# Stick-breaking attention: VectorE makes both maxima of each of the two old steps, then clips the two new ones

## The chip, the cores and the metric

One Trainium2 chip, one core. The number is the device time of the whole program in microseconds (us), from the first to the last thing it does; less is better. Several runs of each kernel are timed, and one more execution is profiled.

## What is computed

Two transformer blocks over 512 tokens of width 1024. The change lies in the stick-breaking attention of the second block (12 heads of 64 features). Cut to what matters:

```python
z = jnp.einsum("bhtd,bhsd->bhts", qb, kb) * scale
causal = s_idx < t_idx
log_not = jnp.where(causal, jax.nn.log_sigmoid(-z), 0.0)
tail = lax.cumsum(log_not, axis=3, reverse=True) - log_not
log_a = jax.nn.log_sigmoid(z) + tail
a = jnp.where(causal, jnp.exp(log_a), 0.0)
outs.append(jnp.einsum("bhts,bhsd->bhtd", a, vb))
```

So each weight is the exponential of its score minus sums of softplus(z) over the later keys.

## The kernel before

Almost all of the program is matrix products on TensorE (PE) with weights that stream in from memory: each 128x128 block is multiplied three times in float32 parts (lines 1155 to 1157), ScalarE (ACT) and GpSimd (POOL) make the rounded weights and their remainders (lines 631 and 533). One stage is different: the stick-breaking attention, which stands between the projections of the second block ("kv") and its output product ("outB"). All five engines run hand-written instruction lists there and meet at semaphores.

The work of that stage is cut into 48 **steps**: a step is one head and one block of 128 keys, and its tiles are 128 keys by 128, 256, 384 or 512 queries. Steps go in **pairs** (two heads, same width): pair p holds steps 2p (called a) and 2p+1 (called b). Four pairs, of widths 128, 256, 384 and 512, make one **round** for two heads; six rounds make 24 pairs, 0 to 23. One step goes through these instructions, named here by what they do:

- TensorE: **scores** (L1471) and the causal mask on top (L1475); they wait until the weights of the pair three earlier have been read out of the same PSUM bank (one of six).
- VectorE (DVE): **clip** (L2025), min(z, 40), from PSUM into a buffer E (named PT for the 128-wide and 384-wide pairs and TMP for the 256-wide and 512-wide ones).
- ScalarE: **exp** (L955) and **ln** of 1+E (L959), both in place in E.
- VectorE: **soft** (L2035), max(E, z) in float32 into a tile of PB or LT, and **round** (L2049), the same maximum rounded into XH. Both wait for ln.
- GpSimd: **low** (L573), the remainder of soft and round, into XL; it waits for round.
- TensorE: **tail** (L1487), which adds the negative sums of XH and XL of this and the earlier key blocks to the scores (2, 4, 6 or 8 matmuls a step); it waits for low.
- ScalarE: **weights** (L1096), exp of the sum; waits for tail. TensorE: **values** (L1499), waits for weights.

No engine overtakes within its list. TensorE's list for pair p is: scores of p, tails of p-2, values of p-3. ScalarE's is written as follows (LAG_T is 4 steps, two pairs), so for pair p: weights-a of p-2, exp-a of p, weights-b of p-2, ln-a, exp-b, ln-b of p.

```python
for t in range(SB_AHEAD, n + LAG_T, 2):
    sb_weights(t - LAG_T)
    if t < n:
        sb_exp_ln(t, lambda: sb_weights(t + 1 - LAG_T))
        sb_exp_ln(t + 1)
```

GpSimd makes the lows in order of steps, with two weight remainders (L533) between pair 3 and pair 4. VectorE's list comes from sb_step (below): for pair p clip-a of p, round-a of p-1, soft-b of p-1, clip-b of p, round-b of p-1, soft-a of p. Once per round it also copies a finished output of two heads out of PSUM (sb_take, L2018). The first two pairs (SB_AHEAD is 4 steps) are begun during the last unit of "kv"; lines 2076 and 2285 call sb_step.

Of the kernel before, what the change touches and what calls it, by code (L numbers as in the profile page):

```python
# [263 lines left out]
SB_AHEAD = 4  # L264
LAG_V = 6
# [3 lines left out]
def program(nc, xT, memT, wstream, small, consts, constsb, out):  # L269
# [4 lines left out]
    with ctx:  # L274
# [167 lines left out]
        def sb_cols(t, width):  # L442

            at = (t // 8 % 2) * (P, 2 * P, 0, 0)[t % 8 // 2]
            return slice(at, at + width)

        SBSTEPS = [(2 * c + r, j) for c in range(6) for j in range(NT - 1, -1, -1) for r in range(2)]
# [24 lines left out]
        def flip_bank(x):  # L472

            own = x["kind"] in ("vs", "vw") or (x["kind"] == "sv" and x["j"] >= 4)
            return x["bank"] if own else 4 + x["f"] % 2
# [1303 lines left out]
        def _(dve):  # L1779
# [195 lines left out]
            def low_b(kv):  # L1975
                dve.wait_ge(b_hi, kv + 1)
                dve.tensor_tensor(BHL[:, :, 2 * NCMP:4 * NCMP], BTL, BHL[:, :, 0:2 * NCMP].bitcast(F),
                                  ALU.subtract).then_inc(b_ready, 1)
# [37 lines left out]
            def sb_take(c):  # L2016
                dve.wait_ge(sb_pv, 8 * (c + 1))
                dve.tensor_copy(W[:, c, :], PS[:, 6 + c % 2, :]).then_inc(sb_o, 1)  # L2018

            def sb_clip_(t):  # L2020
                w = S - SBSTEPS[t][1] * P
                dve.wait_ge(sb_qk, t + 1)
                if t >= 4:
                    dve.wait_ge(sb_hi, t - 3)
                dve.tensor_scalar(ESLOT[t % 4][:, 0:w], PS[:, t % SBANKS, 0:w], SPW, None,  # L2025
                                  ALU.min).then_inc(sb_clip, 1)

            def sb_soft(t):

                w = S - SBSTEPS[t][1] * P  # L2030
                dve.wait_ge(sb_ln, t + 1)
                if t >= 4:
                    dve.wait_ge(sb_lo, t - 3)
                lt = LSLOT[t % 4]
                dve.tensor_tensor(lt[:, 0:w], ESLOT[t % 4][:, 0:w], PS[:, t % SBANKS, 0:w],  # L2035
                                  ALU.max).then_inc(sb_l, 1)

            def sb_round(t):

                w = S - SBSTEPS[t][1] * P  # L2040
                dve.wait_ge(sb_ln, t + 1)
                if t < KC - 1:
                    dve.wait_ge(xh_used, (KC - 1) * XH_USERS.index("kv") + t + 1)
                elif t == KC - 1:
                    dve.wait_ge(unit_done, U0["kv"] + len(JOBS["kv"]))
                c = t // 8 - (t % 8 < 4)
                if c > 0:
                    dve.wait_ge(sb_tri, 8 * c - 1 + t % 2)
                dve.tensor_tensor(XH[:, t % 8, sb_cols(t, w)], ESLOT[t % 4][:, 0:w], PS[:, t % SBANKS, 0:w],  # L2049
                                  ALU.max).then_inc(sb_hi, 1)  # L2050

            def sb_step(t):

                if t < len(SBSTEPS):
                    sb_clip_(t)
                if 2 <= t <= len(SBSTEPS) + 1:
                    sb_round(t - 2)
                if t % 8 == 3 and 0 <= t // 8 - 2 < 5:
                    sb_take(t // 8 - 2)
                if 1 <= t <= len(SBSTEPS):  # L2060
                    sb_soft(t - 1)

            def project(part, norm):

                dve.wait_ge(rstd_ready, NIDX[norm] + 1)
                jobs = JOBS[part]
                rs = RSTD[:, :]
                events = EVENTS["mix1"][0]
                for i, x in enumerate(jobs + [dict(kind="end")]):
                    kind, j = x["kind"], x.get("j")  # L2070
                    last = i == len(jobs) - 1
                    if last:
                        next_input(part, False)
                    if last and part == "kv":
                        for t in range(SB_AHEAD):
                            sb_step(t)
                    if part == "proj1" and kind == "dk" and j == 0:
                        low_b(0)
                    if part == "proj1" and (kind, j) == ("nq", 3):
                        maxima(events[0]["members"])  # L2080
                        maxima(events[1]["members"])
                        scales(events[0]["members"])
                        maxima(events[2]["members"])
                        scales(events[1]["members"])
                    if kind == "vs":
                        maxima(events[4]["members"])
                        scales(events[3]["members"])
                    if kind == "vw":
                        maxima(events[5]["members"])
                        scales(events[4]["members"])  # L2090
                        maxima(events[6]["members"])
                        scales(events[5]["members"])
                    if "t" in x:
                        dve.wait_ge(unit_done, x["u"] + 1)
                        bank = PS[:, x["bank"], :]
                        if "f" in x and x["f"] >= 2:
                            past = FLIPS[x["f"] - 2]
                            dve.wait_ge(roped if past["kind"] in ROTARY else flipped, past["c"])
                        if kind in ROTARY and x["clear"]:
                            dve.wait_ge(turned, x["clear"])  # L2100
                        if kind in ("cg", "cu", "cb"):
                            conv_take(x, bank)
                        elif kind in ("dq", "nq"):
                            dve.scalar_tensor_tensor(PS[:, flip_bank(x), :], bank, QSCALE, rs,
                                                     ALU.mult, ALU.mult).then_inc(taken, 1)
                        elif kind in ROTARY:
                            dve.tensor_tensor(PS[:, flip_bank(x), :], rs, bank, ALU.mult).then_inc(taken, 1)
                        elif kind == "gl":
                            dve.tensor_tensor(SQ[0:2 * NGATE, x["f"] % 2, :], rs[0:2 * NGATE, :],
                                              PS[0:2 * NGATE, x["bank"], :], ALU.mult).then_inc(taken, 1)  # L2110
                        elif "f" in x:
                            dve.tensor_tensor(SQ[:, x["f"] % 2, :], rs, bank, ALU.mult).then_inc(taken, 1)
                        elif kind in ("qa", "qb"):
                            dve.scalar_tensor_tensor(W[:, j + (6 if kind == "qa" else 0), :], bank, QSCALE, rs,
                                                     ALU.mult, ALU.mult).then_inc(taken, 1)
                        else:
                            dst = {"kc": lambda: W[:, 20, :],
                                   "vc": lambda: W[:, 21, :], "sk": lambda: W[:, 8 + j, :]}[kind]()
                            dve.tensor_tensor(dst, rs, bank, ALU.mult).then_inc(taken, 1)

                    if last:
                        next_input(part, True)
                    event = mem_event(part, x.get("slot"))
                    if event is not None:
                        mem_maxima(MEM_BESIDE[part], event)
                    if kind in ("cu", "cb") and (kind, j) != ("cu", 5):
                        conv(x)
                    if event is not None:
                        mem_scales(MEM_BESIDE[part], event)
                    if (kind, j) == ("nq", 3):  # L2130
                        maxima(events[3]["members"])
                        scales(events[2]["members"])
                    if kind in ROTARY:
                        dve.wait_ge(taken, x["t"] + 1)
                        rope(x)
                    if kind == "dv" and j == 3:
                        build_b(0)
                    if kind == "kw":
                        build_b(1)
                    if kind == "dq" and j == 0:  # L2140
                        low_b(1)
# [139 lines left out]
            add_y("down2", "projB", "mixB")  # L2281
            project("projB", "mixB")
            project("kv", "mixB")
            for t in range(SB_AHEAD, len(SBSTEPS) + LAG_V + 3):
                sb_step(t)
            low_o("outB", OUT_ORDER["outB"][0:4])
            sb_take(5)
            low_o("outB", OUT_ORDER["outB"][4:8])
# [168 lines left out]
```

## Time and profile before

| what | us |
|---|---|
| median of 3 runs | 2240.08 (2238.7 to 2245.74) |
| the profiled execution, its own time | 2237.91 |
| its span, first to last instruction | 2236.1 |
| TensorE busy in the span | 2205.2 |
| VectorE busy | 927.3 |
| ScalarE busy | 835.5 |
| GpSimd busy | 961.9 |

The page of the profile gives busy times over the span; in it TensorE is busy nearly all the time, as an average over all stages. The rows further down come from the trace: where an engine's rows show "[idle before <-releaser]", the engine stood still for so long before that row, and the name is what it waited for.

### The profile page before, as it was taken

Reading aid. Unit: us, or ns where it says so; the run is one execution under the profiler, and the core shown is the slowest. Engines: PE = TensorE matmul, PEld = TensorE weight load, DVE = VectorE, ACT = ScalarE, POOL = GpSimd, SP = SyncE. Lnnn points to the kernel's source line nnn. Section 1 sums busy time; section 2 is a strip of 40 time slices with the busy share of each in tenths; the row PEclk is TensorE's granted clock in tenths of the full one; section 3 lists DMA queues with packets and bytes.
Section 4 is the critical chain, followed back from the end, with each engine's and each line's share of the span. In section 5 each row is a group of like instructions: output and inputs, shape, how many; then the busy total and the mean of one; then the engine's idle time right before and its main releaser. Section 6 shows DMA issues by size and latency. Waiting matters only on the chain.

```text
span 2236.1 us, 28152 instructions
## 1 busy us (share of the span) xinstructions
PE 2205.2 (99%) x10358; PEld 1756.0 (79%) x10359; DVE 927.3 (41%) x1334; ACT 835.5 (37%) x1407; POOL 961.9 (43%) x440
## 2 busy tenths in 40 slices
PE   9999999999999999999999999999999899999998
PEld 7888888885567888888878888888877568888887
DVE  4111346568764211244763411134552754111344
ACT  5222326435864322224632422222443654222323
POOL 5444444561005544444534444444343544444444
PEclk9999999999999999999999999999999999999999
DMA  5222332441002323223322222222222002322222
GB/s 193 94 94 98 107 114 94 132 151 38 1 1 76 113 100 104 97 94 113 112 77 94 88 101 94 94 94 95 93 95 76 20 25 91 111 94 94 94 94 75
DMA packets 30812, 202.64 MB, mean 91 GB/s; under 512 B 3600, under 2 KB 4496, under 8 KB 7056
## 3 DMA queue, kind: packets, MB, share of 16 engines
q1 hardware_dynamic: 29520, 198.07, 25.7%
q10 hardware_dynamic: 1216, 3.54, 0.5%
q8 instruction: 49, 0.80, 0.1%
q14 instruction: 27, 0.22, 0.0%
HBM read 198.45 MB, written 2.10 MB: 90 GB/s over the span
## 4 chain that ended last, share of the span: by engine, by line
PE 90%; DVE 5%; POOL 2%; issue 1%; ACT 1%; DMA 0%; SPq 0%; DVEq 0%; POOLq 0%; ACTq 0%
PE PS L1155 28%; PE PS L1157 27%; PE PS L1156 27%; PE PS L1644 1%; PE PS L1598 1%; PE PS L1680 1%; PE PS L1487 1%; DVE NMAX L2148 1%; POOL WL L533 1%; DVE PS L1920 0%; PE PS L1291 0%; DVE XL L1792 0%; PE PS L1471 0%; POOL XL L573 0%; POOL X L565 0%
## 5 line engine op out<-in xcount | busy, mean ns | idle before, releaser
L533 POOL TENSOR_TENSOR WL<-RAW,WH 128x1024 fp32r<-128x1024 f32 x365 | 895.0, 2456 | 1197.7 <-ACT WH L631 1197.5
L1155 PE MATMUL PS<-XH,WH 128*128 128x512 f32 (+1 forms) x2173 | 845.2, 389 | 2.0 <-DVE XL L1792 0.7
L1157 PE MATMUL PS<-XH,WL 128*128 128x512 f32 (+1 forms) x2173 | 837.9, 386 | 0.0
L1156 PE MATMUL PS<-XL,WH 128*128 128x512 f32 (+1 forms) x2173 | 837.3, 385 | 0.0
L631 ACT ACTIVATE WH<-RAW 128x1024 fp32r<-128x1024 f32 x365 | 385.0, 1060 | 1172.7 <-PE PS L1157 1134.9
L1155 PEld LDWEIGHTS PS<-XH,WH 128*128 128x128 f32 x2173 | 408.2, 188 | 89.9 <-issue 5.3
L1157 PEld LDWEIGHTS PS<-XH,WL 128*128 128x128 f32 x2173 | 408.1, 188 | 82.7
L1156 PEld LDWEIGHTS PS<-XL,WH 128*128 128x128 f32 x2173 | 408.4, 188 | 81.7 <-issue 1.7
L1155 PE MATMUL PS<-HHL,WH 128*128 128x512 f32 (+1 forms) x679 | 262.8, 387 | 0.0
L1157 PE MATMUL PS<-HHL,WL 128*128 128x512 f32 (+1 forms) x679 | 262.7, 387 | 0.0
L1156 PE MATMUL PS<-HHL,WH 128*128 128x512 f32 (+1 forms) x679 | 262.6, 387 | 0.0
L1853 DVE TENSOR_TENSOR HHL<-WORK,HHL 128x512 fp32r<-128x512 f32 x60 | 141.0, 2349 | 185.0 <-ACT HHL L824 172.7
L1826 DVE TENSOR_TENSOR Y<-RSTD,PS 128x512 f32<-128x512 f32 x88 | 60.5, 687 | 376.5 <-PE PS L1157 376.5
L1824 DVE TENSOR_TENSOR TMP<-RSTD,PS 128x512 f32<-128x512 f32 x88 | 60.5, 688 | 301.1 <-PE PS L1157 290.0
L1155 PEld LDWEIGHTS PS<-HHL,WH 128*128 128x128 f32 x679 | 127.5, 188 | 26.0
L1157 PEld LDWEIGHTS PS<-HHL,WL 128*128 128x128 f32 x679 | 127.5, 188 | 26.0
L1156 PEld LDWEIGHTS PS<-HHL,WH 128*128 128x128 f32 x679 | 127.5, 188 | 25.9
L1792 DVE SCALAR_TENSOR_TENSOR XL<-X,SM,XH 128x512 fp32r<-128x512 f32 x48 | 49.4, 1046 | 67.1 <-ACT XH L644 66.9
L1829 DVE TENSOR_TENSOR WORK<-SQ,Y 128x512 f32 (+1 forms) x88 | 65.4, 743 | 15.8 <-DVE Y L1826 8.6
L2148 DVE TENSOR_REDUCE NMAX<-PS 128x2 f32<-128x512 f32 (+4 forms) x80 | 53.9, 675 | 20.7 <-PE PS L1610 14.2
L1802 DVE TENSOR_TENSOR ACC<-ACC,SQ 128x512 f32<-128x512 f32 x59 | 45.4, 769 | 35.0 <-ACT SQ L653 30.6
L1858 DVE TENSOR_TENSOR HHL<-WORK,HHL 128x512 fp32r<-128x512 f32 x16 | 39.6, 2473 | 41.1 <-ACT HHL L831 41.1
(259 smaller groups left out, 1604.3 us busy)
## 6 DMA issues: line engine op xcount, KB each, us to landing
RAW<-wstream SPq DMA_DIRECT2D x183, 1024.0 KB, 4.9
X<-xT SPq DMA_DIRECT2D x8, 256.0 KB, 6.3
WORK<-memT ACTq DMA_DIRECT2D x2, 1024.0 KB, 6.1
RAW<-wstream SPq DMA_DIRECT2D x4, 256.0 KB, 6.0
PB<-WORK ACTq DMA_DIRECT2D x8, 127.8 KB, 2.4
CST<-consts SPq DMA_DIRECT2D x1, 827.0 KB, 9.3
outT<-WORK SPq DMA_DIRECT2D x3, 256.0 KB, 2.1
outT<-WORK SPq DMA_DIRECT2D x2, 384.0 KB, 2.7
```

What stands on the lines that cost most here:

```text
L533: pool.tensor_tensor(WL[:, s, :, :].rearrange("p a b -> p (a b)"), RAW[:, s, :], WH[:, s, :, :].rearrange("p a b -> p (a b)").bitcast(F), ...
L631: act.activation(WH[:, v % RING, :, :].rearrange("p a b -> p (a b)"), RAW[:, v % RING, :], ACT.Copy).then_inc(hi_done, 1)
L1155: pe.matmul(o, wh, xh, start=start, stop=False, skip_group_check=parted)
L1156: pe.matmul(o, wh, xl, start=False, stop=False, skip_group_check=parted)
L1157: return pe.matmul(o, wl, xh, start=False, stop=stop, skip_group_check=parted)
L1792: dve.scalar_tensor_tensor(lo, src, gain(name, k), hi.bitcast(F), ALU.mult, ALU.subtract).then_inc(xn_ready, 1)
L1802: dve.tensor_tensor(ACC[:, :], SQ[:, 0, :] if k == 1 else ACC[:, :], SQ[:, k % 2, :], ALU.add).then_inc(sq_added, 1)
L1824: dve.tensor_tensor(TMP[:, s, :], RSTD[:, :], PS[:, bank, :], ALU.mult).then_inc(g_scaled, 1)
L1826: dve.tensor_tensor(Y0[:, :], RSTD[:, :], PS[:, bank + 1, :], ALU.mult).then_inc(gu_free, 1)
L1829: dve.tensor_tensor(h, SQ[:, s, :], Y0[:, :], ALU.mult).then_inc(h_ready, 1)
L1853: dve.tensor_tensor(HL[:, s, :], W[:, bass.ds(i * 2 + (s + 2), 1), :].rearrange("p a b -> p (a b)"), HH[:, s, :].bitcast(F), ALU.subtract) ...
L2148: dve.tensor_reduce(NMAX[:, s:s + 2], PS[:, b:b + 2, 0:y["n"]], AX.X, ALU.max, negate=True).then_inc(nmax_ready, 2)
```

## The change

VectorE's list in the stick-breaking stage is written in another order; all instructions, sizes, buffers and waits stay, and so do the lists of the four other engines. For pair p it is now: soft-a, round-a, soft-b, round-b of p-1, then clip-a, clip-b of p, and the copy of a finished output after them.

```diff
-            def sb_step(t):
-
-                if t < len(SBSTEPS):
-                    sb_clip_(t)
-                if 2 <= t <= len(SBSTEPS) + 1:
-                    sb_round(t - 2)
-                if t % 8 == 3 and 0 <= t // 8 - 2 < 5:
+            def sb_two(t):
+
+                def clips():
+                    for s in (t, t + 1):
+                        if s < len(SBSTEPS):
+                            sb_clip_(s)
+
+                def lows():
+                    for s in (t - 2, t - 1):
+                        if 0 <= s < len(SBSTEPS):
+                            sb_soft(s)
+                            sb_round(s)
+
+                lows()
+                clips()
+                if t % 8 == 2 and 0 <= t // 8 - 2 < 5:
                     sb_take(t // 8 - 2)
-                if 1 <= t <= len(SBSTEPS):
-                    sb_soft(t - 1)
...
-                        for t in range(SB_AHEAD):
-                            sb_step(t)
+                        for t in range(0, SB_AHEAD, 2):
+                            sb_two(t)
...
-            for t in range(SB_AHEAD, len(SBSTEPS) + LAG_V + 3):
-                sb_step(t)
+            for t in range(SB_AHEAD, len(SBSTEPS) + LAG_V + 3, 2):
+                sb_two(t)
```

The first place is VectorE in the middle of the stage, where a 512-wide pair is finished and the 128-wide pair of the next round is clipped (PT and TMP are the buffers E, LT holds soft, XH round, PS the scores in PSUM). Before:

```order
L2025 TENSOR_SCALAR TMP<-PS 128x512 [waits sb_hi,sb_qk]
L2049 TENSOR_TENSOR XH<-PT,PS 128x384 [waits sb_tri,sb_ln]
L2035 TENSOR_TENSOR LT<-TMP,PS 128x512 [waits sb_lo,sb_ln]
L2025 TENSOR_SCALAR PT<-PS 128x128 [waits sb_hi,sb_qk]
L2049 TENSOR_TENSOR XH<-TMP,PS 128x512 [waits sb_tri,sb_ln]
L2035 TENSOR_TENSOR LT<-TMP,PS 128x512 [waits sb_lo,sb_ln]
L2025 TENSOR_SCALAR PT<-PS 128x128 [waits sb_hi,sb_qk]
L2049 TENSOR_TENSOR XH<-TMP,PS 128x512 [waits sb_tri,sb_ln]
```

The same place in the changed kernel:

```order
L2025 TENSOR_SCALAR TMP<-PS 128x512 [waits sb_hi,sb_qk] x2
L2035 TENSOR_TENSOR LT<-TMP,PS 128x512 [waits sb_lo,sb_ln]
L2049 TENSOR_TENSOR XH<-TMP,PS 128x512 [waits sb_tri,sb_ln]
L2035 TENSOR_TENSOR LT<-TMP,PS 128x512 [waits sb_lo,sb_ln]
L2049 TENSOR_TENSOR XH<-TMP,PS 128x512 [waits sb_tri,sb_ln]
L2025 TENSOR_SCALAR PT<-PS 128x128 [waits sb_hi,sb_qk] x2
```

Before, the first 128-wide clip stood behind the soft of step a alone; now both stand behind the soft and the round of step b, which wait for that step's ln (sb_ln).

The second place is VectorE at the begin of the stage: the 128-wide and 256-wide pairs 0 and 1, then the transposed copy of the last "kv" unit but one (SQ; line 2112 before, 2119 after), then the first 384-wide clip. Before:

```order
L2025 TENSOR_SCALAR TMP<-PS 128x256 [waits sb_qk]
L2049 TENSOR_TENSOR XH<-PT,PS 128x128 [waits xh_used,sb_ln]
L2035 TENSOR_TENSOR LT<-TMP,PS 128x256 [waits sb_ln]
L2112 TENSOR_TENSOR SQ<-RSTD,PS 128x512 [waits flipped,unit_done]
L2025 TENSOR_SCALAR PT<-PS 128x384 [waits sb_hi,sb_qk]
L2049 TENSOR_TENSOR XH<-TMP,PS 128x256 [waits xh_used,sb_ln]
```

In the changed kernel:

```order
L2025 TENSOR_SCALAR TMP<-PS 128x256 [waits sb_qk] x2
L2119 TENSOR_TENSOR SQ<-RSTD,PS 128x512 [waits flipped,unit_done]
L2035 TENSOR_TENSOR LT<-TMP,PS 128x256 [waits sb_ln]
L2049 TENSOR_TENSOR XH<-TMP,PS 128x256 [waits xh_used,sb_ln]
L2035 TENSOR_TENSOR LT<-TMP,PS 128x256 [waits sb_ln]
L2049 TENSOR_TENSOR XH<-TMP,PS 128x256 [waits xh_used,sb_ln]
L2025 TENSOR_SCALAR PT<-PS 128x384 [waits sb_hi,sb_qk] x2
```

The soft of step a of pair 1 moved behind the copy, and the first clip of pair 2 behind all four maxima of pair 1.

## Rows read from the trace of the kernel before

**Rows 1.** The page: the span.

```profile
span 2236.1 us, 28152 instructions
```

**Rows 2.** Busy times in one stretch: PE, PEld, DVE, ACT, POOL, then TensorE's granted clock.

```profile
1738.00:1751.00 13.00, 10.64 (x74) 7.46 (x73) 10.36 (x24) 9.24 (x22) 7.14 (x7) 1.00 0.00 1
```

**Rows 3.** The chain that ended last, inside the stage: start, length, what.

```profile
1749.91 4.66 POOL WL L533 x2
...
1764.52 2.55 PE PS L1487 x16
...
1770.12 0.47 DVE PT L2025
...
1773.26 0.60 DVE TMP L2025
...
1778.00 2.55 PE PS L1487 x16
```

**Rows 4.** VectorE in order of time: start, length, what.

```profile
1803.19 0.29 DVE L2025 TENSOR_SCALAR PT<-PS 128x128 f32<-128x128 f32 x1
...
1808.49 0.42 DVE L2035 TENSOR_TENSOR LT<-TMP,PS 128x256 f32<-128x256 f32 x1 [1.59 <-ACT TMP L959]
...
1810.49 0.55 DVE L2025 TENSOR_SCALAR PT<-PS 128x384 f32<-128x384 f32 x1
...
1814.69 0.68 DVE L2035 TENSOR_TENSOR LT<-TMP,PS 128x512 f32<-128x512 f32 x1
1815.29 0.68 DVE L2049 TENSOR_TENSOR XH<-TMP,PS 128x512 fp32r<-128x512 f32 x1
```

**Rows 5.** ScalarE in order of time: exp-a and ln-b of a 384-wide pair.

```profile
1755.69 0.52 ACT L955 ACTIVATE PT<-PT 128x384 f32<-128x384 f32 x1
...
1757.22 0.53 ACT L959 ACTIVATE PT<-PT 128x384 f32<-128x384 f32 x1
```

**Rows 6.** ScalarE: a 512-wide pair from exp-a to ln-b.

```profile
1799.42 0.62 ACT L955 ACTIVATE TMP<-TMP 128x512 f32<-128x512 f32 x1
...
1800.20 0.63 ACT L959 ACTIVATE TMP<-TMP 128x512 f32<-128x512 f32 x1
1800.86 0.63 ACT L955 ACTIVATE TMP<-TMP 128x512 f32<-128x512 f32 x1
1801.53 0.63 ACT L959 ACTIVATE TMP<-TMP 128x512 f32<-128x512 f32 x1
```

**Rows 7.** ScalarE: weights-b 384, the 128-wide pair, weights-a 512, last ln of 256.

```profile
1803.51 0.49 ACT L1096 ACTIVATE PB<-PS 128x384 f32<-128x384 f32 x1 [0.77 <-PE PS L1487]
1803.89 0.30 ACT L959 ACTIVATE PT<-PT 128x128 f32<-128x128 f32 x1
1804.09 0.30 ACT L955 ACTIVATE PT<-PT 128x128 f32<-128x128 f32 x1
...
1806.27 0.60 ACT L1096 ACTIVATE WORK<-PS 128x512 f32<-128x512 f32 x1 [1.54 <-PE PS L1487]
...
1808.79 0.42 ACT L959 ACTIVATE TMP<-TMP 128x256 f32<-128x256 f32 x1
```

**Rows 8.** TensorE: the 256-wide scores, then the first matmul of the 512-wide tails.

```profile
1804.05 0.70 PE L1471 MATMUL PS<-WORK 64*128 64x256 f32 x4
...
1804.78 0.47 PE L1487 MATMUL PS<-XH,SUMS 128*128 128x512 f32 x1
```

**Rows 9.** ScalarE: weights-a of pair 0, exp-a of pair 2, weights-b of pair 23.

```profile
1740.84 0.27 ACT L1096 ACTIVATE PB<-PS 128x128 f32<-128x128 f32 x1
1741.00 0.53 ACT L955 ACTIVATE PT<-PT 128x384 f32<-128x384 f32 x1
...
1820.26 0.60 ACT L1096 ACTIVATE WORK<-PS 128x512 f32<-128x512 f32 x1 [0.67 <-PE PS L1487]
```

**Rows 10.** GpSimd's last two lows; TensorE's first matmul of the last tail-b.

```profile
1816.05 2.54 POOL L573 TENSOR_TENSOR XL<-LT,XH 128x512 fp32r<-128x512 f32 x2 [0.19 <-DVE XH L2049]
...
1818.79 0.44 PE L1487 MATMUL PS<-XH,SUMS 128*128 128x512 f32 x1
```

## The prediction

> **What bounds the kernel now.** I began with the page's span (2236.1 us; its execution took 2237.91 in all, so 1.8 lie around the span) and then looked only at the stage that the change touches [rows 1]. The view of busy times shows that nothing there is full: in 13.00 us TensorE works 10.64, VectorE 10.36, ScalarE 9.24, at a granted clock of 1.00 (the 2.4 GHz level) [rows 2]. So the stage is bound by waits, by which instruction lets which other go. The chain that ended last says how. One round of four pairs lasts 13.48 us, from 1764.52 to 1778.00, and the chain runs through 512-wide tails on TensorE, then through VectorE and GpSimd, then back; on VectorE two clips are pieces of it, 0.47 and 0.60 [rows 3]. They belong to the next pair and stand before a round that GpSimd needs at once. That is the wait which the new order takes away. VectorE's own rows show the other side: a soft waits 1.59 us for an ln of ScalarE [rows 4]. Before, only one soft of each pair stands between the clips and can hold them up.
>
> **What the change does.** It adds and removes no instruction, transfer or wait; only VectorE's order is other. The copy of a finished output moves behind clip-b, where VectorE waits for ln-a anyway, so it costs nothing; without that cover it would cost its own length five times.
>
> Both clips of pair p now stand behind round-b of p-1, which needs ln-b of p-1, the last thing that ScalarE does for p-1. And ScalarE can't begin p before clip-a of p. So the two engines, which overlapped pairs before, now go in turn: clip-a, exp-a, ln-a, exp-b, ln-b, soft-b, round-b, next clip-a. I work out the time from exp-a to the next exp-a. Back-to-back VectorE instructions start 0.08 before the one in front ends (0.68 long, 0.60 apart) [rows 4], so 512 wide counts 0.60, 384 wide 0.47, 256 wide 0.33. A handing over between VectorE and ScalarE I take as 0.03, from soft's start after its ln [rows 4, 7]; nearby rows give the same within 0.02.
>
> From 384 to 512: exp-a to the end of ln-b 2.06 [rows 5], 0.03, soft-b 0.47, round-b 0.47, the 512-wide clip-a 0.68 (as the others of that width [rows 4]), 0.03: 3.74.
>
> From 512 to 128: exp-a to ln-a 0.78, ln-a to exp-b 0.53, exp-b to ln-b 0.67, ln-b 0.63, so 2.61. The rows have 0.66 in place of 0.53, since exp-b waited for its clip there; the new order has that clip ready, and other rows of ScalarE start 0.10 before the end of the one in front [rows 6, 7]. With 0.03, two times 0.60, a 128-wide clip of 0.29 [rows 4] and 0.03: 4.16. The other bound of this term is 4.29.
>
> From 128 to 384, over the 256-wide pair, another wait ends last. ScalarE's list has weights-a of the 512-wide pair before exp-a of the 256-wide one, and weights-b before its ln-a, and they need the 512-wide tails. These stand on TensorE behind the 256-wide scores, which wait for weights-b of the 384-wide pair, which stands behind exp-a of the 128-wide one. Step by step from that exp-a: weights-b 0.20 later (as ln to exp of this width), 0.49 long, 0.05 to the scores, 0.73 to the tails [rows 7, 8], 4.43 from there to the end of ln-b of the 256-wide pair (1809.21 less 1804.78). That last piece is the same chain in both orders. Then 0.03, soft-b 0.33, round-b 0.33, the 384-wide clip 0.55, 0.03: 7.17.
>
> A round is 7.17 + 3.74 + 4.16 = 15.07 instead of 13.48. I walked the other waits along the same clock (scores for weights, tails for lows, soft for the lows of two pairs back); each is met before it is needed, by 0.2 to over 1 us. The tightest is in the first round: GpSimd's two weight remainders (4.66, in the chain before [rows 3]) now have nearly all of the 7.17 to hide in, with under 0.1 to spare.
>
> The begin: exp-a of pair 2 stands at 1741.00, right behind weights-a of pair 0 at 1740.84 [rows 9], so ScalarE's own list holds it and not VectorE. The new order puts four 256-wide maxima ahead of its clip, where one round stood; they wait for nothing by then and add about 3 x 0.33, and I estimate that the clip is still ready in time, so this point stays. The end, from exp-a of pair 23: ln-a ends at 1.41, soft-a 0.03 on, round-a 0.60 on, 0.68 long, 0.08 to GpSimd (1815.97 to 1816.05), its last two lows 2.54, 0.05 (an estimate, as the handing over to the scores) to tail-b, and 1.47 to weights-b [rows 4, 6, 9, 10]: 6.86. Behind weights-b everything is as before.
>
> **The sum.** From exp-a of pair 2 to weights-b of pair 23: 3.74 + 5 x 15.07 + 6.86 = 85.95, against 1820.26 less 1741.00 = 79.26 before [rows 9]. So 6.7 us more: 2237.9 + 6.7 = 2244.6 against the profiled execution. The median of the runs shown is 2.2 above that execution, and would go to 2246.8. I predict 2246. The handing over, 0.01 or 0.02 off at some ten places a round, and the 4.29 are worth up to 1 us each.
>
> **The rivals.**
>
> Faster, because the clips leave the chain. If VectorE never has to wait for ln-b, each round loses the two clips, 0.47 + 0.60, and five of them 5.4: 2232.5, on the scale of the median 2234.7. For it speaks that both clips stand in the chain now [rows 3]. The Trainium skill (Perfetto Trace Analysis, Optimization Strategy) speaks for it as well: find what the gap waits for and make that dependency start sooner. It decides from the point where ScalarE's four passes of a pair last no longer than VectorE's other work between clip-a and soft-a; that work is one clip of 0.29 to 0.68 (plus the copy once a round), the passes 2.06 or more for a 384-wide pair [rows 4, 5]. That is far off: 7 in 100.
>
> No change, because the 256-wide pair doesn't wait. The rounds come earlier after their ln, so the tails might come earlier too and weights-a might never stand in exp-a's way. Then 128 to 384 would take some 5.55 (1.42 for the 128-wide passes and 1.97 for the 256-wide, estimated from the lengths in [rows 7] with a wait-free list, and VectorE between them), a round 13.45, and the end would lie 1.4 earlier than before: 2236.5, on the median's scale 2238.7. Against it: the 256-wide scores are tied to exp-a of the 128-wide pair by ScalarE's list, whatever the lows do. 8 in 100.
>
> Slower still, because VectorE must empty between instructions. Every soft-b, round-b and clip then costs its full length; on the path that is 0.08 at two places in each of three turns, 0.5 a round, 2.5 in five: 2247.1, on the median's scale 2249.3. The rows start early, even soft to round of the same width [rows 4]. The Trainium skill (VectorE: DVE Perf Modes, The DRAIN you can't avoid) says that the next operation does not start until the pipeline is empty, with an exception for one that is not held; the trace here shows the exception, 0.60 for 0.68. 4 in 100.
>
> Slower by much, because TensorE idles more and falls to 1.2 GHz. If its 10.64 us of work a round doubled, five rounds would cost some 50: 2295. But the stretch in which it was busy for 10.64 of 13.00 had clock 1.00 [rows 2], and its share in the new round is about the same. 3 in 100.
>
> **How the numbers follow.** My forecast holds 78 in 100. About 0.3%, 6.7 us, is what a measurement here can tell from no change, and the forecast lies on it; so it gives 41 to slower and 37 to same. With the rivals: faster 7, same 45, slower 48. For the range I take the forecast's own bounds, the two scales (2244.6 and 2246.8) and the spread of the runs of before: 2240.5 to 2251. It leaves out the faster rival, most of the unchanged one and the clock, some 2 in 10 with the tails of the forecast.
>
> **What the profile after would show.** Right: the 512-wide tails start about 15.1 apart instead of 13.48; VectorE waits for ln (L959) at both softs of a pair, some 4 us a round, and hardly for the mask (L1475); ScalarE waits for clips before exp-a; exp-a of pair 2 stays near 1741; weights-b of pair 23 comes near 1827, and everything before 1731 and the distance from there to the end are as before. Wrong: rounds of under 14 us, clips that start without an ln in front, or a tail that waits for GpSimd in the middle of the stage. The forecast falls if ScalarE and VectorE still overlap two pairs somewhere.

## The result and the profile after

The changed kernel took 2245.45 us (median of 8 runs, 2244.39 to 2248.49), the kernel before 2239.96 (8 runs, 2237.33 to 2245.74) in the same comparison: a ratio of 1.0025, with a 95% interval of 1.0017 to 1.0034. So it is slower by 5.5 us, a quarter of a per cent. The profiled execution took 2248.49; the page gives its span, which answers to [rows 1]:

```profile
span 2246.6 us, 28152 instructions
```

The busy times of a stretch one round long, as in [rows 2] (PE, PEld, DVE, ACT, POOL, then the granted clock), in the changed kernel and, below it, in the kernel before:

```profile
1764.50:1779.50 15.00, 12.25 (x81) 7.87 (x80) 10.63 (x26) 9.48 (x25) 6.85 (x8) 1.00 0.01 1
```

```profile
1764.50:1778.00 13.50, 12.54 (x82) 8.09 (x81) 10.61 (x26) 9.69 (x24) 6.98 (x9) 1.00 0.01 1
```

The work is nearly that of before; it is spread over 15.1 us instead of 13.48, so every engine is emptier (TensorE falls from 0.93 of the stretch to 0.82) and the time went into waits. The 13.00 us of [rows 2] lie at the begin of the stage and are not a whole round: TensorE works some 12.5 us in one, not 10.64. Which waits, the view of the stage (1731 to 1830) tells: the sum in us, how often, the longest.

```profile
DVE LT L2035 <- ACT TMP L959: 16.0, 11, 2.6
DVE PB L2035 <- ACT PT L959: 9.6, 12, 1.2
ACT PT L955 <- DVE PT L2025: 7.8, 10, 1.2
ACT TMP L955 <- DVE TMP L2025: 5.5, 7, 1.0
DVE PT L2025 <- PE PS L1475: 0.3, 1, 0.3
```

The same view of the kernel before (1731 to 1822):

```profile
DVE LT L2035 <- ACT TMP L959: 8.6, 5, 2.2
DVE TMP L2025 <- PE PS L1475: 4.4, 11, 0.8
DVE PT L2025 <- PE PS L1475: 3.7, 7, 1.2
DVE PB L2035 <- ACT PT L959: 2.4, 3, 1.1
```

VectorE's soft now waits for ScalarE's ln 25.6 us in 23 waits, one in nearly each pair; before, it was 11.0 in 8. ScalarE's exp waits for VectorE's clip 13.3 in 17; before, the view has no such wait. VectorE hardly waits for the mask any more (0.3 instead of 8.1). Each of the two stands still while the other works. ScalarE's rows over one round show where (start, length, what, and in brackets the idle time before and its releaser):

```profile
1761.70 0.63 ACT L955 ACTIVATE TMP<-TMP 128x512 f32<-128x512 f32 x1 [0.63 <-DVE TMP L2025]
...
1763.67 0.63 ACT L959 ACTIVATE TMP<-TMP 128x512 f32<-128x512 f32 x1
...
1765.86 0.31 ACT L955 ACTIVATE PT<-PT 128x128 f32<-128x128 f32 x1 [1.16 <-DVE PT L2025]
...
1768.84 0.60 ACT L1096 ACTIVATE WORK<-PS 128x512 f32<-128x512 f32 x1 [1.55 <-PE PS L1487]
1769.33 0.41 ACT L955 ACTIVATE TMP<-TMP 128x256 f32<-128x256 f32 x1
...
1773.05 0.52 ACT L955 ACTIVATE PT<-PT 128x384 f32<-128x384 f32 x1 [0.58 <-DVE PT L2025]
...
1776.80 0.63 ACT L955 ACTIVATE TMP<-TMP 128x512 f32<-128x512 f32 x1 [0.78 <-DVE TMP L2025]
```

From the 512-wide exp-a to the next is 15.10: 4.16 to the 128-wide one, 3.47 and 3.72 over the 256-wide to the 384-wide one, 3.75 to the 512-wide one. The exp-a of three pairs waits for its clip; that of the 256-wide pair stands behind weights-a of the 512-wide pair, which waited 1.55 for its tail. VectorE in the same turn from 512 to 128:

```profile
1763.15 0.69 DVE L2035 TENSOR_TENSOR LT<-TMP,PS 128x512 f32<-128x512 f32 x1 [0.89 <-ACT TMP L959]
1763.75 0.68 DVE L2049 TENSOR_TENSOR XH<-TMP,PS 128x512 fp32r<-128x512 f32 x1
1764.35 0.68 DVE L2035 TENSOR_TENSOR LT<-TMP,PS 128x512 f32<-128x512 f32 x1
1764.95 0.68 DVE L2049 TENSOR_TENSOR XH<-TMP,PS 128x512 fp32r<-128x512 f32 x1
1765.55 0.48 DVE L2025 TENSOR_SCALAR PT<-PS 128x128 f32<-128x128 f32 x2
```

The 128-wide clip starts at 1765.55, when ScalarE has been done with the pair since 1764.30 (ln-b, 1763.67 and 0.63) and has only the 384-wide weights-a left to do. Before, each clip stood behind one soft, this one right behind soft-a:

```profile
1760.76 0.68 DVE L2035 TENSOR_TENSOR LT<-TMP,PS 128x512 f32<-128x512 f32 x1
1761.35 0.29 DVE L2025 TENSOR_SCALAR PT<-PS 128x128 f32<-128x128 f32 x1
```

The chain that ended last runs through both engines, then through the detour over TensorE on which the prediction's 7.17 rests, and answers to [rows 3] (start, length, what):

```profile
1764.95 0.68 DVE XH L2049
1765.63 0.21 DVE PT L2025
1765.86 0.02 ACT PT L955
...
1766.08 0.48 ACT PB L1096
...
1766.60 0.70 PE PS L1471 x4
...
1767.52 2.55 PE PS L1487 x16
...
1776.17 0.61 DVE TMP L2025
```

The pieces that [rows 3] showed are still there (the tails of 2.55, a clip for each turn). ScalarE's instructions have joined them: before, the chain ran from 1762 to 1818 over TensorE, VectorE and GpSimd's lows alone. The lows are gone from it between the first round and the last tails.

### The profile page after: what moved, and what is told of

Read it like the earlier page. It is cut to its first block, busy times and chain, and to the rows that moved or that the text cites. A ratio compares the mean times of both kernels' runs of the same rounds, so it can differ in the third digit from the quotient of the medians.

```text
span 2246.6 us, 28152 instructions
## 1 busy us (share of the span) xinstructions
PE 2209.3 (98%) x10358; PEld 1759.0 (78%) x10359; DVE 925.9 (41%) x1334; ACT 834.2 (37%) x1407; POOL 961.5 (43%) x440
## 4 chain that ended last, share of the span: by engine, by line
PE 90%; DVE 5%; issue 2%; ACT 1%; POOL 1%; DMA 0%; SPq 0%; POOLq 0%; DVEq 0%; ACTq 0%
PE PS L1155 27%; PE PS L1156 27%; PE PS L1157 27%; PE PS L1598 1%; PE PS L1644 1%; PE PS L1680 1%; PE PS L1487 1%; DVE NMAX L2155 1%; PE PS L1471 1%; POOL WL L533 1%; DVE PS L1920 0%; PE PS L1291 0%; PE PS L1499 0%; DVE XL L1792 0%; DVE XH L2049 0%
```

## The experiments

Distances are between ScalarE's rows of exp-a, in the order 512 to 128, 128 to 256, 256 to 384, 384 to 512; their sum is a round. Before they were 4.32, 3.19, 2.95 and 3.02: 13.48, and 15.09 in the first round, where two weight remainders on GpSimd stand in the way. "The stage" is from exp-a of pair 2 to weights-b of pair 23, 79.26 before [rows 9]. In each comparison the kernel before ran on the same chip, with a median of 2239.78 (33 runs; for the next four experiments), 2239.93 (20 runs; for the versions with early remainders when first run, the last experiment among them) and 2238.32 (9 runs; for the two that ran side by side).

**The changed kernel again**, to have its rounds from another execution.

> The changed kernel itself, once more, as the control of the three that follow. Theory (VectorE's new list ties clip-a of a pair behind ln-b of the pair before, so that VectorE and ScalarE take turns): a round of four pairs 15.1 us again, the whole 5 to 7 us above the kernel before. Rival (TensorE idles longer and part of the loss is a lower clock, by chance of the execution): the rounds are under 15 us wherever the granted clock is 1.00, and the loss changes from execution to execution by as much as it is.

It took 2245.83 (12 runs), a ratio of 1.0023 [1.0014, 1.0032]. ScalarE's rows:

```profile
1739.98 0.52 ACT L955 ACTIVATE PT<-PT 128x384 f32<-128x384 f32 x1
...
1743.74 0.63 ACT L955 ACTIVATE TMP<-TMP 128x512 f32<-128x512 f32 x1 [0.77 <-DVE TMP L2025]
...
1819.28 0.63 ACT L955 ACTIVATE TMP<-TMP 128x512 f32<-128x512 f32 x1 [0.78 <-DVE TMP L2025]
...
1826.22 0.60 ACT L1096 ACTIVATE WORK<-PS 128x512 f32<-128x512 f32 x1 [0.67 <-PE PS L1487]
```

All five rounds last 15.10 or 15.11, the first too; the stage lasts 86.24 from exp-a of pair 2 at 1739.98.

**Clips between the two steps**: clip-a behind round-a, clip-b behind round-b. In the cut diff, old are the two steps of pair p-1 and new those of pair p.

```diff
-                lows()
-                clips()
...
+                for i in range(2):
+                    if old:
+                        sb_soft(old[i])
+                        sb_round(old[i])
+                    if new:
+                        sb_clip_(new[i])
```

> VectorE's list is soft-a, round-a, clip-a, soft-b, round-b, clip-b: both maxima of a step still stand together, and only the clips move up. Theory: clip-a now waits for ln-a and no more for ln-b; from exp-a to exp-a 2.80 (384 to 512), 2.96 (512 to 128) and 6.58 (128 to 384) in place of 3.74, 4.16 and 7.17, a round of 12.3 to 12.7 (TensorE's own work in a round is then nearly all of it), so 10 to 14 us less than the changed kernel and 4 to 8 us less than the kernel before. Rival (it is the pairing of soft and round of one step, one right behind the other, that costs): no gain, 5 us above the kernel before.

It took 2235.42 (10 runs), a ratio of 0.9969 [0.9958, 0.9980]. The two maxima of a step stay together here, as in the change, and the kernel is faster than before; so it is not the pairing of soft and round that costs, but what stands in front of a clip. Rounds are 12.71. Two rows of VectorE and one of ScalarE, in order of time, show the difference:

```profile
1775.13 0.68 DVE L2049 TENSOR_TENSOR XH<-TMP,PS 128x512 fp32r<-128x512 f32 x1
1775.73 0.28 DVE L2025 TENSOR_SCALAR PT<-PS 128x128 f32<-128x128 f32 x1
...
1776.10 0.30 ACT L955 ACTIVATE PT<-PT 128x128 f32<-128x128 f32 x1
```

The 128-wide clip is done (1776.01) before ScalarE has worked off weights-a of the 384-wide pair, and exp-a has no idle time in front. The first round, 14.54, still shows the remainders.

Against the kernel before, whose clip-a stands earlier still, only one turn of an undisturbed round differs by more than 0.03, that from the 128-wide to the 256-wide exp-a: 3.57 instead of 4.32. There the 384-wide round-b had stood behind the 512-wide clip-b, and in each round a 384-wide tail waited for GpSimd:

```profile
1788.95 0.45 PE L1487 MATMUL PS<-XH,SUMS 128*128 128x384 f32 x1 [0.50 <-POOL XL L573]
```

In this experiment (1788.11) and in the changed kernel that tail waits for nothing. So the change did take away the wait that the prediction named, and lost more than that elsewhere. No run moves that one clip alone.

**Clips around the last round**: clip-a between soft-b and round-b, clip-b last.

```diff
-                lows()
-                clips()
...
+                if old:
+                    sb_soft(old[0])
+                    sb_round(old[0])
+                    sb_soft(old[1])
+                if new:
+                    sb_clip_(new[0])
+                if old:
+                    sb_round(old[1])
+                if new:
+                    sb_clip_(new[1])
```

> VectorE's list is soft-a, round-a, soft-b, clip-a, round-b, clip-b: against the changed kernel clip-a moves ahead of one instruction only, round-b, and still waits for ln-b. Theory: each turn gets shorter by that one instruction, 0.60, 0.47 and 0.33, so a round of 13.7 in place of 15.1; 6 to 7.5 us less than the changed kernel, within 1.5 us of the kernel before. Rival (the place behind ln-b alone decides, or the clock does): like the changed kernel within 2 us.

It took 2238.85 (12 runs), 0.9994 [0.9985, 1.0004], with turns of 3.57, 3.47, 3.39 and 3.29: a round of 13.72 (the first, with the remainders, 14.57). One round instruction less in each turn gives back 0.3 to 0.6 in three of the four, and nothing in the turn that TensorE's tails set (3.47 in both). Within this family of lists, that is the ladder which the turn-taking theory wants: 15.1 with the clip behind round-b, 13.7 with it behind soft-b, 12.7 with it behind round-a.

**ScalarE's two weights together**: VectorE's list as in the change, but ScalarE makes weights-b right behind weights-a, ahead of exp-a, so that the detour over TensorE begins sooner.

```diff
                 sb_weights(t - LAG_T)
+                sb_weights(t + 1 - LAG_T)
                 if t < n:
-                    sb_exp_ln(t, lambda: sb_weights(t + 1 - LAG_T))
+                    sb_exp_ln(t)
                     sb_exp_ln(t + 1)
...
```

> The changed kernel, but ScalarE makes weights-a and weights-b of the pair two earlier one after the other, ahead of exp-a of the new pair (before: exp-a stands between them). Theory: the 256-wide scores no more wait for exp-a of the 128-wide pair, so the way from 128 to 384 gets about 0.5 shorter and the other two stay: a round of 14.5 to 14.6, 2 to 3 us less than the changed kernel, still 3 to 5 us above the kernel before. Rival (VectorE's list alone binds all four pairs, ScalarE's order doesn't matter): no difference from the changed kernel.

It took 2241.21 (12 runs), 1.0002 [0.9992, 1.0011]: less than the changed kernel, as expected, but by 4.6 us and not by 2 to 3, and 1.4 above the kernel before, not 3 to 5. Rounds are 13.94. The turns over the 256-wide pair are 3.26 and 2.90, together 6.16 instead of 7.19, where I had reckoned on half of that gain; the turn in front of the 128-wide pair is 4.04 instead of 4.16. ScalarE's rows (this kernel's line numbers are one lower behind the edit):

```profile
1776.91 0.85 ACT L1096 ACTIVATE PB<-PS 128x384 f32<-128x384 f32 x2
1778.57 0.31 ACT L955 ACTIVATE PT<-PT 128x128 f32<-128x128 f32 x1 [0.81 <-DVE PT L2024]
...
1780.07 0.60 ACT L1096 ACTIVATE WORK<-PS 128x512 f32<-128x512 f32 x1 [0.30 <-PE PS L1486]
```

Weights-a of the 512-wide pair start 1.50 behind the 128-wide exp-a; in the changed kernel it is 2.98 (1765.86 to 1768.84). The 384-wide weights-b now come ahead of the 128-wide exp-a, so the 256-wide scores and the tails behind them start earlier; why that was worth twice what I had expected, the record doesn't break down. In the first round (16.30) GpSimd's remainders are no longer hidden: the turns there are 4.27 and 4.73. The granted clock is lower there too, 0.83 from 1750 to 1760, and this run doesn't separate the two; the end of its stage, 8.20, is longer at a lower clock as well (0.83 from 1820 to 1830).

**The clips between the steps, and GpSimd's two remainders earlier**: one before the lows of pair 0, one before those of pair 1.

```diff
-            split_units(U0["gu1"] + POOL_X_AT, U0["outB"] + 2)
-            low_softplus(0, 8)
-            split_units(U0["outB"] + 2, U0["outB"] + RING)
-            low_softplus(8, len(SBSTEPS))
+            split_units(U0["gu1"] + POOL_X_AT, U0["outB"] + 3)
+            low_softplus(0, 2)
+            split_units(U0["outB"] + 3, U0["outB"] + RING)
+            low_softplus(2, len(SBSTEPS))
```

> The list soft-a, round-a, clip-a, soft-b, round-b, clip-b, and besides GpSimd makes its two weight remainders before the lows of pair 0 and before those of pair 1, in place of both between pair 3 and pair 4. Theory: the first round of the early clips took 14.54 and the later ones 12.71, since 4.66 us of remainders don't fit into that shorter round; now all five are 12.7, 1.8 us less than the early clips alone and 5 to 7 us less than the kernel before. Rival (the first round is long for another reason, such as the begin of the stage): no gain.

It took 2231.5 (5 runs, 2231.19 to 2233.66), 0.9966 [0.9952, 0.9979]: faster than both kernels, by 8.4 and some 14 us. The first 512-wide exp-a rows are one undisturbed round apart, 12.70, and the stage is 73.46 long, 1.8 less than with the early clips alone (75.28), as expected:

```profile
1743.37 0.62 ACT L955 ACTIVATE TMP<-TMP 128x512 f32<-128x512 f32 x1
...
1756.07 0.62 ACT L955 ACTIVATE TMP<-TMP 128x512 f32<-128x512 f32 x1
```

TensorE is busy for 69.47 of these 73.46 us; in the changed kernel's second execution it does about the same work, 70.09, in the 86.24 us of the stage:

```profile
1740.49:1813.95 73.46, 69.47 (x452) 45.99 (x454) 59.71 (x137) 55.33 (x136) 40.93 (x47) 1.00 0.01 1
```

```profile
1739.98:1826.22 86.24, 70.09 (x452) 46.08 (x454) 59.32 (x135) 54.30 (x135) 43.21 (x46) 1.00 0.04 13
```

**The same GpSimd edit alone**, once on the changed kernel and once on the kernel before. It tells whether the remainders cost the change anything.

> The changed kernel with the remainders as early. Theory: in the changed kernel they hide behind the slow turn of VectorE and ScalarE (its first round is 15.1 as all others), so taking them away changes nothing: within 0.5 us of the changed kernel, first round 15.1. Rival (they are a part of what the change costs): up to 1.6 us less.

> The kernel before with the remainders as early. Theory: its first round was 15.09 and the others 13.48 because the lows of pair 4 waited for them; now 13.5, so 1.6 us less. Rival (the first round is long for another reason): no difference.

On the kernel before: 2235.8 (11 runs), 0.9986 [0.9977, 0.9995], all five rounds 13.47 to 13.49, and a stage of 77.63, 1.6 shorter, which is what the first round had cost. The medians differ by 4.1, more than the stage gives; the lowest runs (2237.09 and 2235.46) by 1.6. On the changed kernel the rounds stay at 15.10 where the clock is full, the first included, so the remainders were hidden there. But the time, 2248.37 (6 runs, 1.0032 [1.0020, 1.0044]), was 2.5 above the changed kernel's when it ran again (above, on another chip), where I expected at most 0.5. Its trace has a lower granted clock at two places of the stage and rounds of 15.51 and 15.53 there, and the clock's mean is 0.995 to 0.998 in its runs. To tell a cost of the edit from the clock, both kernels ran once more side by side.

> The changed kernel once more, as the neighbour of the next run on the same chip. By the turns of the two engines: rounds of 15.1 us and a stage of 86 us, 2244 to 2247 us. By the theory that this kernel's rounds vary by themselves from chip to chip: rounds other than 15.1 in some executions at a granted clock of 1.00.

> The changed kernel with the early remainders once more, beside the changed kernel on one chip: its median stood 2.5 us above the changed kernel's, with rounds of 15.10 in its trace as before. If the gap came of a lower clock in those executions, the two medians are now within 1 us, and rounds at a granted clock of 1.00 are 15.1 in both. If the early remainders really cost something outside the rounds, the gap of 2 to 3 us stands again at the same clock, and the trace shows where the span is longer.

The changed kernel took 2248.25 (5 runs, 2244.23 to 2248.7; 1.0043 [1.0029, 1.0056]), the one with early remainders 2246.31 (5 runs, 2244.85 to 2248.84; 1.0036 [1.0022, 1.0049]). The sign of the gap has turned, so a cost of 2 to 3 us is not borne out. A small one is not excluded: the lowest runs lie 0.6 above the changed kernel's here and 0.8 in the comparison across chips. The expectation of less than 1 us between the medians was missed, since five runs of each scatter by more, and so was that of 2244 to 2247 for the changed kernel. In the changed kernel's trace all rounds are 15.10 to 15.13 at a clock of 1.00; in the other one three are 15.10 or 15.11 and two are 15.54 and 15.55, in stretches like this one, with a clock of 0.83:

```profile
1760.00:1770.00 10.00, 9.76 (x56) 7.12 (x57) 6.12 (x16) 6.38 (x16) 3.51 (x5) 0.83 0.00 0
```

**Early clips, early remainders and both weights together**, to see whether the two gains add.

> Early clips, early remainders, and ScalarE's two weights together ahead of exp-a. Theory: a round of the early clips (12.7) is 0.3 to 0.4 above TensorE's own work in it, so little is left: a round of 12.4 to 12.7, 0 to 2 us less than without the third edit. Rival (the weights in front of exp-a hold the exponentials of the 384-wide and 512-wide pairs up): a round of over 13, 2 us or more above it.

It took 2233.25 (9 runs), 0.9972 [0.9962, 0.9982], 1.8 above the version without the third edit, and its rounds are 12.76 (the first 12.94): nothing gained, where I expected 0 to 2 us. The profiled run has a clock of 0.83 from 1810 to 1820, at the end of its stage; the lowest runs (2231.38 and 2231.19) differ by 0.2. ScalarE's rows:

```profile
1762.96 0.60 ACT L1096 ACTIVATE WORK<-PS 128x512 f32<-128x512 f32 x1 [0.83 <-PE PS L1486]
1763.45 0.41 ACT L955 ACTIVATE TMP<-TMP 128x256 f32<-128x256 f32 x1
```

The 256-wide exp-a now waits for both weights of the 512-wide pair and starts 4.33 behind the 128-wide one, which the next turn makes up (2.15). With the clips early, the earlier weights only trade one wait for another.

## Why the prediction was right, and where not

The forecast was 6.7 us more in the stage; the second execution of the changed kernel, at full clock through the stage, shows 7.0. By the terms of the sum:

| term | before | forecast | measured |
|---|---|---|---|
| exp-a of pair 2 to that of pair 3 | 2.88 | 3.74 | 3.76 |
| five rounds | 69.02 | 75.35 | 75.54 |
| exp-a of pair 23 to its weights-b | 7.36 | 6.86 | 6.94 |
| the stage | 79.26 | 85.95 | 86.24 |

- *The turns.* 3.74, 4.16 and 7.17 were forecast; 3.75, 4.16 and 7.19 were measured. The other bound of 4.29 did not come: exp-b stands without idle time behind ln-a. The mechanism is shown by the ladder of the clip's place, the detour over TensorE by the experiment with the weights together, which takes 1.03 from that turn, 0.12 from the one in front of the 128-wide pair and nothing from the one in front of the 512-wide pair (3.74).
- *Which wait ends last in a turn.* I let ln-b hold soft-b, and expected VectorE to wait at both softs of a pair, some 4 us a round. The view counts waits at soft-a alone (23 for 24 pairs, 25.6 us or 4.3 a round), because round-a is still running when soft-b could begin. In three of the four widths ln-b holds soft-b all the same, as forecast. In a 128-wide pair (ScalarE's ln-b, then VectorE's round-a and soft-b):

```profile
1766.98 0.31 ACT L959 ACTIVATE PT<-PT 128x128 f32<-128x128 f32 x1
...
1766.99 0.28 DVE L2049 TENSOR_TENSOR XH<-PT,PS 128x128 fp32r<-128x128 f32 x1
1767.32 0.29 DVE L2035 TENSOR_TENSOR PB<-PT,PS 128x128 f32<-128x128 f32 x1
```

  Soft-b starts 0.33 behind round-a, where VectorE's other instructions of this width start 0.20 apart, and 0.03 behind the end of ln-b. For the 256-wide and 384-wide pairs it is 0.41 instead of 0.34 and 0.50 instead of 0.47. Only in the 512-wide pair soft-b (1764.35) follows round-a by 0.60, as VectorE's own list has it, 0.05 behind the end of ln-b: there the route from ln-a over four maxima and the one over ln-b are equally long within 0.02, so the sum did not suffer.
- *The remainders* are hidden, as forecast, and as narrowly: the chain of the second execution runs through them in the first round (1749.04, 4.67 long), a 128-wide tail waits 0.21 for GpSimd there, and the round is still 15.10. With them moved away no round gets shorter, and with the early clips they show at once (14.54 against 12.71).
- *The begin.* exp-a of pair 2 stands at 1739.98 and 1740.25 in the two executions of the changed kernel at full clock, 1740.43 with the early remainders on the kernel before, and 1741.00 before. The change does not delay it; half a microsecond is scatter. In the profiled execution of the result it stands at 1742.83, with a clock of 0.66 from 600 to 610 us, and in two more executions with a low clock there (0.66 and 0.62) at 1742.97 and 1744.51. From weights-b of pair 23 to the span's end it is 415.9 (2242.1 less 1826.22), against 415.8 before.
- *The rivals.* Clips that leave the chain, or a 256-wide pair that doesn't wait, would have made rounds of under 13.5: not seen. The emptying of VectorE between instructions neither: soft and round stay 0.60 apart for 0.68 of length in the new order. The faster rival did name a real gain, in another order: with the clip behind round-a the rounds fall to 12.71, 0.77 below those of before; its estimate was 1.07.
- *The clock* was the weak step. I gave 3 in 100 to a fall to 1.2 GHz for the whole stage, with some 50 us, and held the clock for constant otherwise, since I took TensorE's share of busy time to stay. That premise was wrong: 10.64 of 13.00 was no round, and in a round the share went from 0.93 to 0.82. In the event it fell in short pieces and in some executions only. In the profiled one, one round took 15.56, and the end 8.16 instead of 6.94 (1822.58 to 1830.74), 1.7 us together; the clock fell outside the stage too, as said of the begin. The same rounds at full clock in other executions of the same program show that the change's own 7 us do not come from this. That the falls account for all of the scatter in the times is argued from each run's mean clock, not shown run by run: the changed kernel's runs at 0.999 took 2243.86 to 2244.58, those at 0.995 and 0.996 2248.25 to 2248.7.

The gap of the medians (5.5, 6.0 and 9.9 us in three comparisons) therefore seems to move with how many runs of either kernel meet such falls. Between the lowest runs of each it is steady: 7.1, 6.9 (2243.86 less 2236.99) and 7.0, as in the traces. That the median came within 0.6 of the forecast 2246 is in part luck: three sets of runs of this kernel had medians of 2245.45, 2245.83 and 2248.25. In the same way the best version's 8.4 us are more than its stage gives (79.26 less 73.46, 5.8); between lowest runs it is 2237.09 less 2231.19, 5.9.

## What to carry to other kernels

Where two engines hand the same tiles back and forth, look at what stands between one engine's last result for the old tile and its first for the next one: if that first result stands behind a wait for the other engine's last instruction, the two work in turns, however empty both are. Put the instruction that feeds the other engine right behind the first half of the old work: here that place alone moved a round between 12.7, 13.7 and 15.1 us. Earlier is not always better: in the order of before it stood in front of work that a third engine waited for, and a round took 13.5. And work of a third engine that a slow turn hides comes back when the turn gets shorter, so move it in the same edit.

## What the runs showed of the hardware

TensorE's granted clock fell for a few microseconds in the stage in some executions and not in others of the same program. A 384-wide tail matmul in the changed kernel's third trace, at full clock (start, length), and before and after it two rows with TensorE's idle time in that trace:

```profile
1744.96 0.49 PE L1471 MATMUL PS<-WORK 64*128 64x128 f32 x4 [1.32 <-ACT WORK L1096]
...
1760.85 0.33 PE L1487 MATMUL PS<-XL,SUMS 128*128 128x384 f32 x1
...
1823.74 0.50 PE L1487 MATMUL PS<-XH,SUMS 128*128 128x512 f32 x1 [2.01 <-POOL XL L573]
```

In its neighbour with the early remainders the clock goes to 0.50 of full speed, the 1.2 GHz level, from about 1761 to 1764.5, and the same matmul takes 0.46:

```profile
1760.24 0.49 PE L1471 MATMUL PS<-WORK 64*128 64x128 f32 x4 [1.32 <-ACT WORK L1096]
...
1761.02 0.46 PE L1487 MATMUL PS<-XL,SUMS 128*128 128x384 f32 x1
```

```profile
1762.00:1763.00 1.00, 1.00 (x6) 1.00 (x6) 1.00 (x3) 0.49 (x1) 0.89 (x1) 0.50 0.00 0
```

TensorE had stood idle for 1.32 before 1760.24. In the other trace it stood idle for as long (1744.96) and for longer (2.01) without a fall in the stage, so the idle time alone does not tell the two apart, and what does so stays open. Such a fall cost 0.41 to 0.46 us in a round and 1.2 at the end of the stage. In a round the loss lies in one turn, from the 128-wide to the 256-wide exp-a (3.9 instead of 3.47), and it is less than the stretch at half clock is long.
